# A state-space scan in chunks of four tokens, laid under the projections, with the decode attention behind the prompt's steps

### What is the reference?

```python
mod = silu(c) @ ada_w + ada_b                    # 1024 x 6144: shift, scale, gate, twice
h = rmsnorm(x) * (1 + scale1) + shift1
q, k, v, u = split(h @ w_in)                     # four times 512 columns
att = dilated_attn(q, k, v)                      # prompt: causal; samples: 2,048 cached rows
# state-space part: 32 groups of 16 channels, 64 complex states each
bu = einsum(u, bbar)                             # input of each state
h_t = abar * h_{t-1} + bu_t                      # complex, over the positions
y = Re(C h) + d_skip * u
y = gelu(y); y = (y @ glu_a) * sigmoid(y @ glu_b)
x = x + g1 * (concat(rmsnorm(att), rmsnorm(y)) @ w_out)
h2 = rmsnorm(x) * (1 + scale2) + shift2
x = x + g2 * moe(h2)                             # top 2 of 16 experts, SwiGLU
```

### Which lines change?

Each token of a chunk of four gets 32 rows of a tile of 128, so that one state step covers four tokens: `u` is projected first, directly into that layout (`u_in`), the scan runs over 128 chunks instead of 512 tokens, and `km` holds what the tokens of one chunk give one another. The columns of tokens are ordered by their place in the chunk. Only the first four columns of `ada_w` come ahead of the projections; the other eight come in halves through two small buffers, and their matmuls stand between those of the projections, as do the state-space part's. The shift and scale are applied to the transposed `h`. Q, K and V are all projected in transposed form, and V is transposed back. K of the first group of sequences is used between the flips of the bias tables; the second group's keys and all values stand in one row behind the prompt's last attention step. K and V now come in pieces of four sequences, in a ring of three buffers. The prompt's scores have one pair of PSUM banks instead of two. The first expert weights are asked for in another order.

```diff
--- before.py
+++ after.py
...
-R1 = 4
+R1 = 3
 R2 = 6
-N_ADA, N_WIN = 12, 4
-IT_ADA, IT_WIN = 0, N_ADA
-IT_OH = IT_WIN + N_WIN
-IT_KV = IT_OH + 1
-IT_WO = IT_KV + 2 * NSEQ
-N_ITEMS = IT_WO + 2
+N_ADA = 12
+
+CT = 4
+NCH = SEQ // CT
+NCOL = NSEQ + NCH
+BATCH = ((0, 3), (3, 3), (6, 3), (9, 3), (12, 2), (14, 2))
+N_KV = 16
...
+    seq = [("a0", 0), ("a1", 1), ("a2", 2), ("a3", 0), ("U", 1), ("Q", 0), ("K", 1), ("V", 0)]
+    seq += [(("kv", i), (2, 1)[i % 2] if i < 6 else (0, 2, 1)[(i - 6) % 3]) for i in range(N_KV + 2)]
...
+        ada_half(4, 0)
+        ada_half(4, 1)
+        sp.wait_ge(s("ada"), 4)
+        fill("Q", win_col(0))
+        for c in range(5, 8):
+            ada_half(c, 0)
+            ada_half(c, 1)
+        sp.wait_ge(s("u"), len(BATCH))
+        fill("K", win_col(1))
+        for c in range(8, N_ADA):
+            ada_half(c, 0)
+            ada_half(c, 1)
+        sp.wait_ge(s("z"), 8)
+        fill("V", win_col(2))
...
+        def kv(i):
+            slot, _ = RING_AT["kv", i]
+            if i == 0:
+                sp.wait_ge(s("ada"), N_ADA)
+            elif i == 1:
+                sp.wait_ge(s("z"), 16)
+            elif i < 6:
+                sp.wait_ge(s("kvu"), i - 1)
+            elif i == 6:
+                sp.wait_ge(s("z"), 24)
+            else:
+                sp.wait_ge(s("kvu"), i - 2)
+            r = ring[slot]
+            if i >= N_KV:
+                c = i - N_KV
+                sp.dma_start(r[:, :].rearrange("p (k n) -> p k n", k=KD), wo_v[:, :, 512 * c:512 * (c + 1)])\
+                    .then_inc(rfull[slot], 16)
+                return
...
+        kv(0)
         sp.wait_ge(s("gst"), 16)
+        sp.wait_ge(s("hout"), len(BATCH))
...
+        for i in range(1, N_KV + 2):
+            kv(i)
...
+        sp.wait_ge(s("glut"), 16)
+        sp.wait_ge(s("sm"), HEADS // 2 * QT)
+        for n in (6, 7, 8, 9):
+            first_half(n)
+        sp.wait_ge(s("dOp"), 2)
         sp.wait_ge(s("attS"), 1)
...
+        def turn_back(b):
+            sl_, n = batch(b)
+            cs, sn, h = cosT[:, sl_, :], sinT[:, sl_, :], hb[b % 2]
+            gr, gi = xr[b % 2][:, 0:n, :], xi[b % 2][:, 0:n, :]
+            hr, hi = h[:, 0, 0:n, NSEQ + 1:NCOL + 1], h[:, 1, 0:n, NSEQ + 1:NCOL + 1]
+            pool.wait_ge(s("scan"), b + 1)
+            if b >= 2:
+                pool.wait_ge(s("yp"), b - 1)
+            tt(hr, gr, cs, ALU.mult)
+            o(tt(hi, gr, sn, ALU.mult))
+            o(tt(gr, gi, sn, ALU.mult))
+            o(tt(gi, gi, cs, ALU.mult))
+            tt(hr, hr, gr, ALU.subtract)
+            o(tt(hi, hi, gi, ALU.add))
+            for c in range(2):
+                pool.tensor_copy(last[:, 16 * c:16 * c + 16][:, sl_], h[:, c, 0:n, NCOL])
+                ins = pool.tensor_copy(h[:, c, 0:n, 0:NSEQ], h0[:, c, sl_, :])
+            ins.then_inc(s("hout"), 1)
...
+        def turn_in(b):
+            sl_, n = batch(b)
+            cs, sn = cosT[:, sl_, :], sinT[:, sl_, :]
+            re, im = [ps[:, 4 + c, 0:NCOL * n].rearrange("p (a b) -> p a b", a=n) for c in range(2)]
+            bre, bim = re[:, :, NSEQ:NCOL], im[:, :, NSEQ:NCOL]
+            xr_, xi_ = xr[b % 2][:, 0:n, :], xi[b % 2][:, 0:n, :]
+            dve.wait_ge(s("xp"), b + 1)
+            if b >= 2:
+                dve.wait_ge(s("hout"), b - 1)
+            tt_(xr_, bre, cs, ALU.mult)
+            tt_(ta[:, 0:n, :], bim, sn, ALU.mult)
+            tt_(xi_, bim, cs, ALU.mult)
+            tt_(tb[:, 0:n, :], bre, sn, ALU.mult)
+            v.tensor_copy(xs[:, 0, sl_, :], re[:, :, 0:NSEQ])
+            v.tensor_copy(xs[:, 1, sl_, :], im[:, :, 0:NSEQ]).then_inc(s("buread"), 1)
+            dve.wait_ge(s("buread"), b + 1)
+            tt_(xr_, xr_, ta[:, 0:n, :], ALU.add)
+            o(tt_(xi_, xi_, tb[:, 0:n, :], ALU.subtract))
+            for i in range(n):
+                m = mag4[:, sl_.start + i:sl_.start + i + 1].broadcast_to([P, NCH])
+                for a in (xr_, xi_):
+                    ins = v.tensor_tensor_scan(a[:, i, :], m, a[:, i, :], 0.0, ALU.mult, ALU.add)
+            ins.then_inc(s("scan"), 1)
...
+        def u_in(b):
+            sl_, n = batch(b)
+            r = ring_wait(pe, "U")
+            if b >= 2:
+                pe.wait_ge(s("ue"), b - 1)
+            for i in range(n):
+                c0 = 32 * (sl_.start + i)
+                for k in range(KD):
+                    for j in range(CT):
+                        ins = mm(ps[32 * j:32 * j + 32, b % 2, NCOL * i:NCOL * (i + 1)],
+                                 r[:, 512 * k + c0:512 * k + c0 + 32], hT[:, k, j, :], start=k == 0, stop=k == KD - 1,
+                                 tile_position=(0, 32 * j))
+            ins.then_inc(s("u"), 1)
...
+        def x_in(b):
+            sl_, n = batch(b)
+            pe.wait_ge(s("ue"), b + 1)
+            if b == 0:
+                pe.wait_ge(s("act_prep"), KME)
+            else:
+                pe.wait_ge(s("buread"), b)
+            for c in range(2):
+                for i in range(n):
+                    ins = mm(ps[:, 4 + c, NCOL * i:NCOL * (i + 1)], bp[c][:, sl_.start + i, :],
+                             up[:, sl_.start + i, :], start=True, stop=True)
+            ins.then_inc(s("xp"), 1)
+        def y_out(b):
+            sl_, n = batch(b)
+            pe.wait_ge(s("hout"), b + 1)
+            if b == 0:
+                pe.wait_ge(s("dve_prep"), KMD)
+            if b >= 2:
+                pe.wait_ge(s("gel"), b - 1)
+            for i in range(n):
+                t = sl_.start + i
+                out = ps[:, 6 + b % 2, NCOL * i:NCOL * (i + 1)]
+                mm(out, km[:, t, :], up[:, t, :], start=True, stop=False)
+                for c in range(2):
+                    ins = mm(out, cq[c][:, t, 1:CT + 1, :].rearrange("p a b -> p (a b)"), hb[b % 2][:, c, i, 0:NCOL],
+                             start=False, stop=c == 1)
+            ins.then_inc(s("yp"), 1)
+        pe.wait_ge(s("act_prep"), HMA)
+        pe.wait_ge(s("dve_prep"), HMD)
+        u_in(0)
+        ada_half(0)
+        u_in(1)
+        ada_half(1)
+        km_in()
+        for b in range(2, 6):
+            u_in(b)
+            ada_half(b)
+        pe.wait_ge(s("dve_prep"), CQ4)
+        x_in(0)
+        for c in range(4):
+            z_half(2 * c)
+            ada_half(6 + 2 * c)
+            z_half(2 * c + 1)
+            ada_half(7 + 2 * c)
+            x_in(c + 1)
+            if c >= 2:
+                y_out(c - 2)
+        for c in range(4):
+            z_half(8 + 2 * c)
+            if c == 0:
+                ada_half(14)
+            z_half(9 + 2 * c)
+            if c == 0:
+                ada_half(15)
+                x_in(5)
+            y_out(2 + c)
...
+        def dec_keys(g, q):
+            r = ring_wait(pe, ("kv", 4 * g + q))
+            if q == 0:
+                if g == 0:
+                    pe.wait_ge(s("pool_prep"), QBD)
+                    pe.wait_ge(s("ve"), NT)
+                else:
+                    pe.wait_ge(s("dPTe"), 2 * g)
+            for part, (c0, c1) in enumerate(((0, 512), (512, CK))):
+                for n4 in range(4):
+                    ins = mm(ps[32 * n4:32 * n4 + 32, 5 + part, 0:c1 - c0], qbd[:, 4 * g + n4, q, :],
+                             r[:, CK * n4 + c0:CK * n4 + c1], start=q == 0, stop=q == 3, tile_position=(0, 32 * n4))
+            ins.then_inc(s("kvu"), 1)
...
+        for h in range(2, HEADS):
+            flip(h)
+            if h % 2 == 0:
+                dec_keys(0, h // 2 - 1)
+        dec_keys(0, 3)
...
-            if st >= 2:
-                pe.wait_ge(s("sm"), st - 1)
+            if st >= 1:
+                pe.wait_ge(s("sm"), st)
...
+            if st == 1:
+                dec_probs_t(0)
+            if st == 2:
+                ssm_samples_t()
+        for q in range(4):
+            dec_keys(1, q)
+        for m in range(4):
+            dec_values(0, m)
+        dec_probs_t(1)
+        for m in range(4):
+            dec_values(1, m)
...
-        KEY_STEPS = {0: (0, 0), 1: (0, 1), 10: (1, 0), 11: (1, 1)}
-        VALUE_STEPS = {5: (0, 0), 6: (0, 1), 14: (1, 0), 15: (1, 1)}
-        for i in range(16):
-            s5_in(i)
-            if i == 2:
-                pe.wait_ge(s("ctn"), 1)
-            if i >= 2:
...
-            if i in KEY_STEPS:
-                dec_keys(*KEY_STEPS[i])
-            if i in VALUE_STEPS:
-                dec_values(*VALUE_STEPS[i])
```

More of the change, by code:

```diff
@@ new lines, in _build @@
+    cT, cE = [at(n, [P, KD, NC], SSM + 5632 + 288 * i) for i, n in enumerate(("cT", "cE"))]
+    assert NPAR * 4 <= 2304
+    hb = [at(f"state{i}", [P, 2, 3, NCOL + 1], HB + 3296 * i) for i in range(2)]
+    cq1, cq2 = at("cq_t1", [P, STT, 32], HB), at("cq_t2", [P, STT, 32], HB + 2048)
+    xsq = at("x_squares", [P, D], HB)
+    dO = at("dO", [P, 2, AW], HB)
+    dP = at("dP", [P, DK], HB + 4096)
+    qbd = at("qbd", [P, NSEQ, 4, 32], SC + 1216)
+    sqd = at("square_dump", [P, AW], SC + 5312)
@@ L472, in _ @@
```

(284 more changed lines are left out.)

1215 lines of the change are left out of this document (496 added, 719 removed).

### What did one profiled run look like?

How to read it: one execution, slowest core, us unless ns; L and a number is a source line. 1 busy time by engine, 2 the same in 40 slices (tenths; PEclk the granted TensorE clock), 3 DMA queues, 4 the chain that set the end, 5 groups by cost and what they waited for, 6 DMA issues and landing times.

```text
span 1001.3 us, 11305 instructions
## 1 busy us (share of the span) xinstructions
PE 742.6 (74%) x4478; PEld 442.8 (44%) x4478; DVE 361.5 (36%) x754; ACT 150.4 (15%) x318; POOL 223.5 (22%) x337
## 2 busy tenths in 40 slices
PE   1545799999876877565686995399669999997900
PEld 1434687485644664544342554244224444433300
DVE  2104123310253699999621545511001111110028
ACT  1032000002245110001030211001001011010032
POOL 1206200001383376766600000100000000000053
PEclk9677899998598759696777985599889999999965
DMA  9979910145100782425135239579999963999752
GB/s 297 383 161 373 391 44 9 65 158 176 66 7 1 167 359 109 187 75 220 57 124 114 70 130 329 207 248 318 385 407 396 366 242 104 387 395 396 311 200 89
DMA packets 85515, 213.40 MB, mean 213 GB/s; under 512 B 3916, under 2 KB 13292, under 8 KB 83253
## 3 DMA queue, kind: packets, MB, share of 16 engines
q1 hardware_dynamic: 74182, 183.14, 51.1%
q0 software_dynamic: 5232, 19.02, 5.9%
q10 hardware_dynamic: 6048, 10.51, 2.9%
HBM read 198.73 MB, written 19.17 MB: 218 GB/s over the span
## 4 chain that ended last, share of the span: by engine, by line
PE 47%; DVE 19%; DMA 12%; SPq 9%; issue 6%; POOL 3%; ACT 2%; ACTq 0%; DVEq 0%; POOLq 0%
PE ps L2176 12%; PE ps L1838 9%; PE ps L2216 7%; DMA ring<-in_ada_w 6%; SPq L554 5%; PE ps L2078 5%; DMA whalf<-in_w_down 4%; PE ps L1821 3%; DVE s_gi L1342 3%; DVE s_xi L1329 2%; PE ps L1747 2%; DVE s_gr L1340 2%; DMA ring<-in_w_in 2%; SPq L509 2%; SPq L483 1%
## 5 line engine op out<-in xcount | busy, mean ns | idle before, releaser
L2176 PE MATMUL ps<-whalf,xgT 128*128 128x512 f32 (+2 forms) x576 | 175.5, 624 | 16.0 <-DMA whalf<-in_w_up 12.0
L2176 PEld LDWEIGHTS ps<-whalf,xgT 128*128 128x128 f32 (+2 forms) x576 | 67.4, 159 | 116.2 <-issue 111.3
L2216 PE MATMUL ps<-whalf,aT 128*128 128x512 f32 (+2 forms) x288 | 88.1, 632 | 13.0 <-DMA whalf<-in_w_down 11.2
L1838 PE MATMUL ps<-hT,ring 128*128 128x272 f32 x384 | 90.2, 398 | 2.1 <-DMA ring<-in_w_in 2.1
L1838 PEld LDWEIGHTS ps<-hT,ring 128*128 128x128 f32 x384 | 73.9, 193 | 18.1 <-issue 2.6
L2078 PE MATMUL ps<-ring,mixT 128*128 128x512 f32 x128 | 63.2, 655 | 9.4 <-DVE pt L1470 9.2
L1758 PE MATMUL ps<-ring,silu_c 128*32 128x128 f32 x768 | 35.6, 362 | 43.2 <-DMA ring<-in_ada_w 41.5
L738 POOL DMA_INDIRECT xg<-h_d,gidx x12 | 11.5, 955 | 244.4 <-PE ps L1747 211.1
L2216 PEld LDWEIGHTS ps<-whalf,aT 128*128 128x128 f32 (+2 forms) x288 | 33.4, 160 | 60.7 <-issue 58.3
L1758 PEld LDWEIGHTS ps<-ring,silu_c 128*32 128x32 f32 x768 | 31.2, 148 | 46.6 <-issue 31.8
L2078 PEld LDWEIGHTS ps<-ring,mixT 128*128 128x128 f32 x128 | 26.6, 212 | 44.1 <-issue 33.8
(11 more groups left out here) (375 smaller groups left out, 1116.4 us busy)
## 6 DMA issues: line engine op xcount, KB each, us to landing
whalf<-in_w_gate SPq DMA_DIRECT2D x32, 1024.0 KB, 10.0
whalf<-in_w_up SPq DMA_DIRECT2D x32, 1024.0 KB, 14.7
whalf<-in_w_down SPq DMA_DIRECT2D x32, 1024.0 KB, 16.2
ring<-in_ada_w SPq DMA_DIRECT2D x12, 2048.0 KB, 19.5
ring<-in_cache_k SPq DMA_DIRECT2D x8, 1792.0 KB, 7.7
ring<-in_cache_v SPq DMA_DIRECT2D x8, 1792.0 KB, 15.2
ring<-in_w_in SPq DMA_DIRECT2D x4, 2048.0 KB, 18.5
y_d<-ysb ACTq DMA_DIRECT2D x12, 512.0 KB, 6.3
```

What stands on the lines that cost most here:

```text
L1838: ins = mm(out, r[:, 512 * k + P * c:512 * k + P * (c + 1)], hT[:, k, cols], start=k == 0, stop=k == KD - 1)
L2176: ins = mm(out[cols, :], xgT[b][:, k, cols], r[:, 512 * (k % 4):512 * (k % 4 + 1)], start=k == 0, stop=k == KD - 1, **tile_at(m_, n))
L2216: ins = mm(ps[cols, 6 + n2, :], aT[:, t % 2, c, cols], r[:, c0:c0 + 512], start=c == 0, stop=c == 3, **tile_at(m_, n))
```

### How fast was the old version?

| what | value |
| --- | --- |
| time, median of 3 runs (lowest to highest) | 1004.01 us (1003.82 to 1005.75) |
| the profiled execution | 1003.11 us, span of its records 1001.3 us |
| TensorE matmuls busy | 742.6 us, 74% of the span |
| VectorE, ScalarE, GpSimd busy | 361.5, 150.4, 223.5 us |
| mean granted TensorE clock | 0.845 of full speed |
| moved by DMA | 213.40 MB, 213 GB/s over the span |

### Faster or slower?

New time over old: 0.8933, so faster.

The kernel takes 896.58 us (median of 4 runs, 895.32 to 901.58) against 1004.71 us (1003.82 to 1005.75): a ratio of 0.8933, with a 95% interval of 0.8897 to 0.8969. The profiled execution has a span of 895.4 us, 105.9 less than the span of before.

What follows compares the result with a forecast made beforehand. The prediction took DMA waits to bound the front, VectorE the state-space row, TensorE the projections and DMA the decode row. Its terms, -177 - 33 - 17 + 24 + 45 + 5 + 50 = -103 us, gave 902 us, range 868 to 938.

Steps and rivals of the forecast that it cites:

- front, to the first projection: Ahead of the projections: about 15 MB of loads, 47 us, then a chain; first projection at 80 instead of 112.7 us, gain 33.
- projections, tables, chunk matmuls, to the first scores: Projections' row, bound by TensorE: 24 us of ada columns and about 45 us of chunk matmuls, GLU, transposes added; 17 of tables removed.
- prompt's attention, to its last output: Prompt's attention: having one pair of score banks costs some 5 us.
- state-space steps out, decode row in: After the prompt's attention: 156 us row and 21 us of earlier steps removed, DMA-bound decode row of about 50 us added.
- The two large terms: Front 33 us shorter; state-space row and steps before it, 177 us, removed against about 50 us of decode row added.
- a third of the elements: State-space rotations, now over chunks: about a third of the elements, fitting beside the projections, where VectorE was busy 29 of 119 us.
- the 21 us of steps counted ahead of the old row: Steps before the state-space stretch: 21 us, counted as removed along with the 156 us row.
- this term: Projections' row: eight ada columns taken in at 3.0 us each, 24 us added.
- The attention's 5 us: Prompt's attention: one pair of score banks costs some 5 us.
- the output projection, routing and experts keep their length: From the decode's end on: these stages keep their length, no change in time.
- The way to a slower kernel that the forecast named: Dense projections' row, about 210 us of TensorE work, drops to the lower clock, adding 110 us, about 1011 us; slower: chance 0.03.

### Why the forecast held, and where it did not

The main cause: work bound by another engine than TensorE left the path. The state-space steps, in whose row VectorE was busy for 147.9 of 155.7 us, are done over chunks of four tokens and stand beside the projections, which TensorE bounds; and the front waits for four columns of `ada_w` instead of twelve. With the chunked steps put back into a row of their own, they took 51.4 us and the kernel 944.3 instead of 896.6: 47.7 of the 108.1 us gained hang on the cover, a wait of 9.1 us for GpSimd's GLU blocks among them. With all of `ada_w` put back ahead of the projections, through the two half buffers, the kernel took 936.6 us. These 40.0 us overstate the order of the columns, since that front is 18.4 us longer than the one of the kernel before; an estimate from the profiles before and after (37.7 us less front, 16 us more of `ada_w` in the projections' row) is 22. No run undoes the chunks alone. Their part is read from two rows, 156 and 51 us, and about half of it goes into the decode attention, which had run hidden beside VectorE and now stands in a row of 50 us.

The forecast was 902 us, and 896.6 was measured. By stretch, from the two profiles, cut at the same work in both:

| stretch | forecast, us | measured, us |
| --- | --- | --- |
| front, to the first projection | -33 | -37.7 (112.7 to 74.95) |
| projections, tables, chunk matmuls, to the first scores | +52 | +54.1 (150.1 to 204.2) |
| prompt's attention, to its last output | +5 | +15.9 (57.3 to 73.2) |
| state-space steps out, decode row in | -127 | -129.3 (179.3 to 50.0) |
| from there to the loads for the second norm | 0 | -14.5 (22.1 to 7.6) |
| the rest | 0 | +5.6 (479.8 to 485.4) |
| sum | -103 | -105.9 |

That the time came within 6 us is in part luck, as misses of up to 14.5 us cancel.

- The two large terms, the front and the exchange of the state-space row for the decode row, have the right mechanism, and sizes that cancel within them. For the decode row, 16.5 MB at 320 GB/s were forecast to take 50 us; it took 49.9, but moved 18.2 MB at 364 GB/s (an estimate from rate and length), as the first loads of the output projection's weights fall into it. With a quarter of those bytes of K and V it took 24.9, so DMA does bound it. For the front, 47 us of loads and a chain behind them to 80 us were forecast; DMA was busy until about 55 us (a share of 0.96, then of 0.02 until 65), and the chain behind it ended at 74.95.
- For the shorter state-space steps the forecast named a third of the elements; it is a quarter, 32 scans of 128 columns for 128. VectorE was busy for 44.4 us with them in a row of their own, three tenths of the 147.9. Of the 21 us of steps counted ahead of the old row, 7.0 were the attention's sums of squares, which stay (3.7 us, now behind the decode row).
- The projections' row came out 2 us over its forecast by two misses. A column of `ada_w` was priced at 3.0 us from a mean over stretches at both clock levels; at a granted clock of 1.00 it took 2.0, so this term is 16 and not 24 us. The tables, chunk matmuls and waits together added 38 us net, where 28 was forecast.
- The attention's 5 us were forecast for a wrong reason, and it became 15.9 us longer. The forecast named the single pair of banks for the scores. The change had also cut the two banks of the output to one, and the trace shows TensorE waiting three times 3.3 us until ScalarE had copied it; with a second output bank alone the attention took 65.3 instead of 73.2 us and the kernel 887.3, while the scores kept their one pair. A further 6.4 us TensorE waited ahead of the second scores, nearly all of it until VectorE had ended the state-space part's norms, which the change put there. This step failed.
- The forecast said that the output projection, routing and experts keep their length, and left out the tail behind the state-space row (22.1 us before, 7.6 after), of which the state-space norms now stand in that wait. It also missed that 4 MB of expert weights are now asked for ahead of the small loads for the second norm: from SyncE's first small load to VectorE's first sum of the output projection it takes 32.2 us instead of 24.2. With those 4 MB put behind the small loads, VectorE waited 16.0 us for these instead of 24.6, but then 10.0 us for the rows of x, and the kernel took 902.8 us. The Trainium skill, on the page "DMA: Bandwidth & Descriptors", section "Two DMAs through the same engine are not ordered", says that descriptors within one queue of a DMA engine start in order; the trace fits that, as in either order what stood behind the 4 MB in SyncE's queue came later.
- The way to a slower kernel that the forecast named, the dense row of projections at the lower clock, did not happen: the granted clock was 0.99 over its 204 us, the 2.4 GHz level. In the run with all of `ada_w` ahead, where TensorE was busy for 30 of 57 us ahead of the first projection, the granted clock of that stretch was 0.50, the 1.2 GHz level, and a half column took 1.94 us.

### What carries over to other kernels?

A stage that one engine bounds can be hidden beside a stage that another bounds, and cutting its work first, here by four tokens a step, helps it to fit. Then ask what had been hidden beside the stage before: here the loads of K and V, which a row of 50 us now waits for. And when buffers are taken away, follow each of their readers in the trace: the largest new wait, 9.8 us in all, came from the output bank that ScalarE empties, not from the scores.

### What did the hardware show?

VectorE's instructions that read two tiles in SBUF take up to 2.7 times as long while GpSimd's products and sums run, and those with one input in PSUM do not. From the timeline of a run with the state-space steps in a row of their own:

```profile
204.38 0.55 DVE L1462 TENSOR_TENSOR s_xi<-s_xi,s_tb 128x384 f32<-128x384 f32 x1
205.30 0.40 DVE L1466 TENSOR_TENSOR_SCAN s_xi<-mag,s_xi 128x128 f32<-128x128 f32 x1
207.04 0.99 POOL L691 TENSOR_TENSOR state<-s_xr,cosT 128x384 f32<-128x384 f32 x1 [28.05 <-DVE s_xi L1466]
207.33 0.55 DVE L1455 TENSOR_TENSOR s_ta<-ps,sinT 128x384 f32<-128x384 f32 x1
209.06 1.36 POOL L693 TENSOR_TENSOR s_xr<-s_xi,sinT 128x384 f32<-128x384 f32 x1
209.49 1.35 DVE L1462 TENSOR_TENSOR s_xi<-s_xi,s_tb 128x384 f32<-128x384 f32 x1
210.51 1.19 POOL L694 TENSOR_TENSOR s_xi<-s_xi,cosT 128x384 f32<-128x384 f32 x1
210.88 1.10 DVE L1466 TENSOR_TENSOR_SCAN s_xr<-mag,s_xr 128x128 f32<-128x128 f32 x1
```

Until 207.04 us GpSimd is idle: the difference takes 0.55 us and a scan 0.40. With GpSimd at work the same instructions take 1.35 and 1.10, while the product with an input in PSUM keeps its 0.55. The Trainium skill, on the page "SBUF — State Buffer", section "Who interferes with whom", says that a VectorE instruction with two SBUF inputs contends with a GpSimd instruction that reads SBUF, because its second input comes through a read interface that both share. The difference, the scan and the product agree with that. Under the projections this costs the kernel no time that the trace shows: TensorE is busy for 198 of 204 us there and waits neither for VectorE nor for GpSimd.
